# The last projection of a two-block network by one level of Strassen's scheme: seven products for eight, in two passes over the depth

### What is the reference?

```python
def swiglu_ffn(h, w_ffn_in, w_ffn_out):          # h 512x1024, w_ffn_in 1024x5632, w_ffn_out 2816x1024
    gate, up = jnp.split(h @ w_ffn_in, 2, axis=-1)
    return (jax.nn.silu(gate) * up) @ w_ffn_out  # the last projection

# end of second_block
h = rmsnorm(x, pre_ffn_g[l]) * (1.0 + sc2) + sh2
y = swiglu_ffn(h, w_ffn_in[l], w_ffn_out[l])
x = x + ga2 * rmsnorm(y, post_ffn_g[l])
```

### What does the change do?

The 22 feature tiles are taken as 11 pairs, and 512 tokens as two halves of 256. With Strassen's scheme the 2 x 2 blocks (token half, feature tile of the pair) times (feature tile of the pair, column half) need seven block products instead of eight. The products are spread over two passes over the depth, since their sums don't fit in PSUM at once. The first pass takes four products in each of the 11 chunks (24 matmuls a chunk), the second three (18 matmuls a chunk), 462 matmuls together; each chunk of weights is loaded in both passes, 22 loads for 11.

VectorE forms the sums and differences of the activations (`gF`, under the first half of the feed-forward) and of the weights (`weight_sums`, two operations a chunk, in `raw` before the split). The four activation factors of the first pass are split under the first half of the feed-forward (`pair_lo`), the three of the second pass (`rest_hi`, `rest_lo`, 768 columns) during the projection. A chunk of the second pass is split over 1536 of its 2048 columns. A fourth slot for weights lies where `hL` was: from the fourth chunk of the projection on, a chunk is loaded when the chunk four before it is done. The banks of the first pass are copied or added into `parts` during the second. At the end the halves are put together on VectorE, part of the scaling is done on GpSimd, and the token tiles end in the order 2, 3, 0, 1. Some semaphores are merged to free numbers.

```diff
-N_CHUNKS = C_DOWN2 + FT // 2
+PAIRED = FT // 2
+C_REST = C_DOWN2 + PAIRED
+N_CHUNKS, N_LOADS = C_REST, C_REST + PAIRED
...
+RING4 = C_DOWN2 + 2
+def slot_of(c):
+    return c % SLOTS if c < RING4 else (0, 3, 1, 2)[(c - RING4) % 4]
+def loads_up_to(c):
+    return sum(slot_of(x) == slot_of(c) for x in range(c + 1))
+assert [slot_of(RING4 - x) for x in (3, 2, 1)] == [0, 1, 2]
+PAIR_W = HALF_L = 256
+T_SUM, T_LOW, T_DIFF, T_HIGH, T_LAST, T_ROW1, T_ROW2 = range(7)
+W_A11, W_A21, W_A12, W_A22 = range(4)
...
+        gH = over("gH", [P, PAIRED, 4, PAIR_W], U + 56 * KB, R)
+        pair_at = [U + 7 * KB * q for q in range(8)] + [HALF_AT] + [H0 - 16 * KB + 7 * KB * q for q in range(2)]
+        gF = [over(f"gF{q}", [P, 7, PAIR_W], at) for q, at in enumerate(pair_at)]
+        gL = [over(f"gL{q}", [P, 7, PAIR_W], at, R) for q, at in enumerate(pair_at)]
+        parts, gained = over("parts", [P, TT, 7 * PAIR_W], U), over("gained", [P, TT, 7 * PAIR_W], U + 28 * KB)
+        raw3, WH3 = over("raw3", [P, CH], H0 + 16 * KB), over("WH3", [P, CH], H0 + 24 * KB, R)
+        WL3 = over("WL3", [P, CH], H0 + 16 * KB, R)
...
             def load_chunk(c):
-                if c >= SLOTS:
-                    sp.wait_ge(s.mm_done, 16 * (c - SLOTS + 1))
-                sp.dma_start(raw[:, c % SLOTS, :], weights[c]).then_inc(raw_in[c % SLOTS], 16)
+                sp.wait_ge(s.mm_done, 16 * (c - (SLOTS if c <= RING4 else SLOTS + 1) + 1))
+                sp.dma_start(raw_of(c), weights[c if c < C_REST else c - PAIRED]).then_inc(raw_in[slot_of(c)], 16)
...
-            pool.wait_ge(s.mm_done, 16 * C_DOWN2)
+            pool.wait_ge(s.mm_done, 16 * (C_DOWN2 + 4))
             pool.dma_start(x_tok[:, :, :], x_rows.rearrange("(t p) c -> p t c", p=P)).then_inc(s.rows_in, 16)
+            pool.wait_ge(s.rows_in, 32)
+            for t in range(TT):
+                pool.wait_ge(s.row_ready, t + 1)
+                nc.gpsimd.tensor_tensor(piece(gained, t, 1), piece(parts, t, 1), gpB[:, CW:D], mult)\
+                    .then_inc(s.gain_row1, 1)
...
             def split_hi(c, width=CH):
-                slot = c % SLOTS
-                act.wait_ge(raw_in[slot], 16 * (c // SLOTS) + 16)
-                A(WH[:, slot, 0:width], raw[:, slot, 0:width], ACT.Copy).then_inc(s.hi_done, 1)
+                if c >= C_DOWN2:
+                    act.wait_ge(s.w_sum, 2 * (c - C_DOWN2) + 2)
+                else:
+                    act.wait_ge(raw_in[slot_of(c)], 16 * loads_up_to(c))
+                A(hi_of(c, 0, width), raw_of(c, 0, width), ACT.Copy).then_inc(s.hi_done, 1)
...
-                A(tA[:, j, :], bank[2 * (t % 3)][:, :], ACT.Silu).then_inc(s.ffn_silu, 1)
-                act.wait_ge(s.bank_free, B_UP2 + 2 * t + 2)
-                A(GH[:, t, :], tB[:, j, :], ACT.Copy).then_inc(s.ffn_hi, 1)
+                A(scratch[:, j, :], bank[2 * (t % 3)][:, :], ACT.Silu).then_inc(s.ffn_silu, 1)
+                if j:
+                    act.wait_ge(s.ffn_mul, FT + 3 * (t // 2) + 3)
+                    A(gH[:, t // 2, :, :], gF[t // 2][:, 0:4, :], ACT.Copy).then_inc(s.ffn_hi, 1)
             pin_ln_exp()
-            for q in range(FT // 2 - 2):
-                split_hi(C_DOWN2 + q + 2)
-            for i in range(2 * TT):
-                t, half = divmod(i, 2)
-                act.wait_ge(s.y_done, i + 1)
-                A(scratch[:, half, :], bank[i][:, :], ACT.Square, accum_out=ysum[:, i:i + 1]).then_inc(s.yy_ready, 1)
-                if half:
-                    act.wait_ge(s.yy_ready, 3 * KT + i + 1)
-                    act.wait_ge(s.y_scaled, 3 * KT + 3 * t + 1)
-                    own.link(A(yscale[:, t:t + 1], ysum[:, i:i + 1], ACT.Ln, bias=ybias[:, t:t + 1], scale=1.0 / D))
-                    A(yscale[:, t:t + 1], yscale[:, t:t + 1], ACT.Exp, scale=-0.5).then_inc(s.root_ready, 1)
+            def rest_hi(q):
+                act.wait_ge(s.mm_done, 16 * (C_DOWN2 + q) + 16)
+                A(gH[:, q, 0:3, :], gF[q][:, 4:7, :], ACT.Copy).then_inc(s.ffn_hi, 1)
+            def keep(n, banks, t, half):
+                act.wait_ge(s.y_done, n)
+                for x in range(2):
+                    A(piece(parts, t + x, half), bank[banks + x][:, :], ACT.Copy).then_inc(s.copied, 1)
+            for i in range(2 * PAIRED - 2):
+                if i == PAIRED + 1:
+                    keep(1, 6, 2, 1)
+                    keep(2, 2, 0, 0)
+                    keep(3, 4, 0, 1)
+                split_hi(C_DOWN2 + i + 2, split_width(C_DOWN2 + i + 2))
+                if 2 <= i < PAIRED + 2:
+                    rest_hi(i - 2)
+            def row_square(n, t, half, src):
+                if n >= 2:
+                    act.wait_ge(s.yy_ready, 3 * KT + n - 1)
+                A(scratch[:, n % 2, :], src, ACT.Square, accum_out=ysum[:, 2 * t + half:2 * t + half + 1])                    .then_inc(s.yy_ready, 1)
+            for t in range(TT):
+                act.wait_ge(s.row_ready, t + 1)
+                row_square(t, t, 1, piece(parts, t, 1))
+            for n, t in enumerate((2, 3, 0, 1)):
+                if t >= 2:
+                    act.wait_ge(s.row_ready, t + 3)
+                    row_square(TT + n, t, 0, bank[t][:, :])
+                else:
+                    act.wait_ge(s.row_ready, 7 + t)
+                    row_square(TT + n, t, 0, piece(parts, t, 0))
+                act.wait_ge(s.yy_ready, 3 * KT + 5 + n)
+                act.wait_ge(s.y_scaled, 3 * KT + BIAS_AT[t])
+                own.link(A(yscale[:, t:t + 1], ysum[:, 2 * t:2 * t + 1], ACT.Ln, bias=ybias[:, t:t + 1], scale=1.0 / D))
+                A(yscale[:, t:t + 1], yscale[:, t:t + 1], ACT.Exp, scale=-0.5).then_inc(s.root_ready, 1)
...
             def split_lo(c, width=CH):
-                slot = c % SLOTS
                 dve.wait_ge(s.hi_done, c + 1)
-                TT_(WL[:, slot, 0:width], raw[:, slot, 0:width], WH[:, slot, 0:width], sub).then_inc(s.lo_done, 1)
+                TT_(lo_of(c, 0, width), raw_of(c, 0, width), hi_of(c, 0, width), sub).then_inc(s.lo_done, 1)
+            def weight_sums(c):
+                dve.wait_ge(raw_in[slot_of(c)], 16 * loads_up_to(c))
+                a11, a21 = raw_of(c, CW * W_A11, CW * W_A11 + CW), raw_of(c, CW * W_A21, CW * W_A21 + CW)
+                a12, a22 = raw_of(c, CW * W_A12, CW * W_A12 + CW), raw_of(c, CW * W_A22, CW * W_A22 + CW)
+                if c < C_REST:
+                    TT_(a21, a21, a22, add).then_inc(s.w_sum, 1)
+                    TT_(a12, a11, a22, sub).then_inc(s.w_sum, 1)
+                else:
+                    TT_(a21, a21, a11, add).then_inc(s.w_sum, 1)
+                    dve.wait_ge(s.w_sum, 2 * (c - C_DOWN2) + 1)
+                    TT_(quarters(c, 0, 3, 2), quarters(c, 0, 3, 2), quarters(c, 2, 4), add).then_inc(s.w_sum, 1)
...
+            def pair_lo(q):
+                dve.wait_ge(s.ffn_hi, FT + q + 1)
+                TT_(gL[q][:, 0:4, :], gF[q][:, 0:4, :], gH[:, q, :, :], sub).then_inc(s.ffn_lo, 1)
             for t in range(FT):
                 j = t % 2
+                if t >= FT - 2:
+                    weight_sums(C_UP2 + t + 2)
                 if t:
                     split_lo(C_UP2 + t + 2)
                 if 1 <= t <= KT:
                     if t > 4:
                         dve.wait_ge(s.rows_out, 64 * (t - 3))
                     V.transpose(xB[:, (t - 1) % 4, :], xT[:, t - 1, :]).then_inc(s.turned, 1)
+                q = t // 2
+                if t == 2 * 8:
+                    dve.wait_ge(s.rows_out, 64 * (KT + 1))
                 dve.wait_ge(s.ffn_silu, FT + t + 1)
                 dve.wait_ge(s.mm_done, done(C_UP2 + t, 1, 2))
-                TT_(tB[:, j, :], tA[:, j, :], bank[2 * (t % 3) + 1][:, :], mult).then_inc(s.bank_free, 2)
-                dve.wait_ge(s.ffn_hi, FT + t + 1)
-                TT_(GL[:, t, :], tB[:, j, :], GH[:, t, :], sub).then_inc(s.ffn_lo, 1)
-
-            for q in range(FT // 2 - 2):
-                split_lo(C_DOWN2 + q + 2)
+                TT_(gF[q][:, 1 + j:4 + j:2, :], scratch[:, j, :].rearrange("p (h c) -> p h c", h=2),
+                    bank[2 * (t % 3) + 1][:, :].rearrange("p (h c) -> p h c", h=2), mult).then_inc(s.bank_free, 2)
+                if j:
+                    dve.wait_ge(s.bank_free, B_UP2 + 2 * t + 2)
+                    TT_(gF[q][:, T_ROW1:T_ROW2 + 1, :], gF[q][:, T_LOW:T_DIFF + 1, :], gF[q][:, T_HIGH:T_LAST + 1, :],
+                        add).then_inc(s.ffn_mul, 1)
+                    TT_(gF[q][:, T_SUM, :], gF[q][:, T_LOW, :], gF[q][:, T_LAST, :], add).then_inc(s.ffn_mul, 1)
+                    dve.wait_ge(s.ffn_mul, FT + 3 * q + 2)
+                    TT_(gF[q][:, T_DIFF:T_HIGH + 1, :], gF[q][:, T_DIFF:T_HIGH + 1, :], gF[q][:, T_LOW:T_LAST + 1:3, :],
+                        sub).then_inc(s.ffn_mul, 1)
+                elif t:
+                    pair_lo(q - 1)
+            pair_lo(PAIRED - 1)
+            def rest_lo(q):
+                dve.wait_ge(s.ffn_hi, FT + PAIRED + q + 1)
```

(210 more changed lines are left out.)

### What did one profiled run look like?

How to read it: one execution, slowest core, us unless ns; L and a number is a source line. 1 busy time by engine, 2 the same in 40 slices (tenths; PEclk the granted TensorE clock), 3 DMA queues, 4 the chain that set the end, 5 groups by cost and what they waited for, 6 DMA issues and landing times.

```text
span 1346.8 us, 15738 instructions
## 1 busy us (share of the span) xinstructions
PE 1327.9 (99%) x6461; PEld 1077.6 (80%) x6461; DVE 901.4 (67%) x1126; ACT 526.4 (39%) x747; POOL 83.8 (6%) x148
## 2 busy tenths in 40 slices
PE   7999999999999999999999999999999999999998
PEld 4799688778888888887888777778878888888886
DVE  4787878988777777678758899766875433332224
ACT  4552444344334443222422666774333222222112
POOL 0000001000000001010000100000002220000000
PEclk9999999999999999999999999999999999999999
DMA  9543046324445555654123211112224332224331
GB/s 390 191 141 126 17 155 220 125 78 175 163 162 196 171 183 186 217 202 173 71 94 98 90 64 63 63 63 96 98 86 131 116 115 94 94 98 161 107 104 63
DMA packets 32887, 176.47 MB, mean 131 GB/s; under 512 B 4128, under 2 KB 4400, under 8 KB 17840
## 3 DMA queue, kind: packets, MB, share of 16 engines
q1 hardware_dynamic: 19440, 128.78, 26.7%
q0 software_dynamic: 13376, 46.69, 10.8%
HBM read 171.26 MB, written 4.20 MB: 130 GB/s over the span
## 4 chain that ended last, share of the span: by engine, by line
PE 90%; DVE 5%; issue 2%; ACT 2%; DMA 2%; SPq 0%; DVEq 0%; ACTq 0%
PE bank L1475 27%; PE bank L1477 26%; PE bank L1476 26%; PE bank L1814 2%; PE bank L1815 2%; PE bank L1820 2%; PE bank L1680 1%; DMA adaf<-ada 1%; PE bank L2010 1%; PE bank L1980 1%; DVE WL L830 1%; DVE sums L1174 1%; PE bank L1998 1%; PE bank L1997 1%; DMA raw<-weights 1%
## 5 line engine op out<-in xcount | busy, mean ns | idle before, releaser
L1475 PE MATMUL bank<-hH,WH 128*128 128x512 f32 x992 | 390.1, 393 | 0.9 <-DVE WL L830 0.6
L830 DVE TENSOR_TENSOR WL<-raw,WH 128x2048 fp32r<-128x2048 f32 x103 | 234.5, 2278 | 230.2 <-ACT WH L372 230.2
L1477 PE MATMUL bank<-hH,WL 128*128 128x512 f32 x992 | 386.4, 390 | 0.0
L1476 PE MATMUL bank<-hL,WH 128*128 128x512 f32 x992 | 386.2, 389 | 0.0
L372 ACT ACTIVATE WH<-raw 128x2048 fp32r<-128x2048 f32 x106 | 201.5, 1904 | 237.3 <-DMA raw<-weights 237.3
L1475 PEld LDWEIGHTS bank<-hH,WH 128*128 128x128 f32 x992 | 186.3, 188 | 42.6 <-issue 3.3
L1477 PEld LDWEIGHTS bank<-hH,WL 128*128 128x128 f32 x992 | 186.2, 188 | 39.6
L1476 PEld LDWEIGHTS bank<-hL,WH 128*128 128x128 f32 x992 | 186.3, 188 | 37.6 <-issue 0.2
L859 DVE SCALAR_TENSOR_TENSOR ada_acc<-ada_half,csil,ada_acc 128x1024 f32<-128x1024 f32 x70 | 89.7, 1281 | 6.4 <-DMA ada_half<-ada_later 3.8
L1307 DVE SCALAR_TENSOR_TENSOR cacc<-uT,vec,cacc 128x511 f32<-128x511 f32 (+29 forms) x120 | 83.3, 755 | 0.0
L335 POOL DMA_DIRECT2D ada_half<-ada_later x80 | 42.4, 530 | 571.8 <-DVE ada_acc L859 333.4
(11 more groups left out here) (333 smaller groups left out, 2075.1 us busy)
## 6 DMA issues: line engine op xcount, KB each, us to landing
raw<-weights SPq DMA_DIRECT2D x108, 1024.0 KB, 4.9
ada_half<-ada_later POOLq DMA_DIRECT2D x80, 512.0 KB, 4.4
adaf<-ada SPq DMA_DIRECT2D x8, 1024.0 KB, 19.8
xT<-x_t SPq DMA_DIRECT2D x4, 512.0 KB, 5.7
x_rows<-xB POOLq DMA_DIRECT2D x32, 64.0 KB, 2.2
x_tok<-x_rows POOLq DMA_DIRECT2D x1, 2048.0 KB, 10.9
out_t<-x_tok SPq DMA_DIRECT2D x8, 256.0 KB, 2.0
ctxT<-ctx_t SPq DMA_DIRECT2D x1, 1024.0 KB, 28.6
```

The costliest lines, as they stand in the source:

```text
L830: TT_(WL[:, slot, 0:width], raw[:, slot, 0:width], WH[:, slot, 0:width], sub).then_inc(s.lo_done, 1)
L1475: mm(o, lh, rh, start=start, stop=False, skip_group_check=skip)
L1476: mm(o, lh, rl, start=False, stop=False, skip_group_check=skip)
L1477: return mm(o, ll, rh, start=False, stop=stop, skip_group_check=skip)
```

### How long did it take before?

| | |
|---|---|
| time, median of 3 runs | 1348.56 us (1347.37 to 1348.98) |
| span of the profiled execution | 1346.8 us |
| TensorE (PE) busy | 1327.9 us, 99% |
| VectorE (DVE) busy | 901.4 us, 67% |
| ScalarE (ACT) busy | 526.4 us, 39% |
| chain that ended last | PE 90%, DVE 5%, issue 2%, ACT 2%, DMA 2% |
| granted TensorE clock, all 40 slices | 0.9 or more |
| a weight chunk of 1024 KB, from issue to landing | 4.9 us (median of 108) |

### What was predicted before the run?

TensorE bounds the old projection, 125 us in all; changed, the preparation chain does: last chunk ready at 136 us, then 16.5 us of ending, 152.5 us together, 27 us longer. Forecast 1375 us, range 1365 to 1384.

### Did it help?

Run time went up by 2.0%.

The kernel with the change takes 1376.45 us (median of 4 runs, 1374.94 to 1376.62) against 1348.24 us before (median of 4). The ratio is 1.020, 95% interval 1.0186 to 1.0214: 28 us slower. The forecast was 1375 us.

A forecast was written before the change was run, and what follows sets the result against it.

The forecast's parts named there:

- serial chain: Projection, VectorE and ScalarE: issue order chains sums, high parts and low parts, 7.6 us an iteration against TensorE's 5.4.
- The saving on TensorE: Projection: 462 matmuls instead of 528 at 0.227 us each, 104.7 us for 119.7, 15 us less.
- The ending: After the last chunk is ready: 24 matmuls, about twelve VectorE operations, four scaled additions, ScalarE's root and store: 16.5 us.
- The preparation of one chunk: Projection: 7.6 us in the first pass; in the second 7.2 for the first four chunks, then 5.35.
- hand-overs: Passing work between VectorE and ScalarE in a chunk's preparation: 0.2 us, included in the 7.6 us an iteration.
- The rival: Projection: VectorE's some 90 us overlap under TensorE's 104.7, only the ending's some 5 us paid: 1339 us; chance faster 0.06.

### Why was the prediction right?

**The main cause: the order of the two queues.** The forecast was 1375 us, 27 us slower, and 1376.5 us were measured, 28 us slower. The change was predicted slower because each chunk's preparation is a serial chain across two in-order engines, and a chunk now gives TensorE only 5.4 or 4.1 us of matmuls to hide it, where it gave 10.9. That was right. VectorE formed the sums, stood 2.71 us until ScalarE had made the weights' high part and, behind it, the high part of the second pass's factors, and only then made both low parts: 7.08 us a chunk, where TensorE needs 5.4. With VectorE's low part of the factors moved one iteration (one chunk) later, and nothing else, the iteration fell to 5.48 us and the kernel from 1376.5 to 1362.6 us. With the copies of the finished banks also moved forward it took 1356.1 us, and with the sums also one chunk ahead 1350.4 us, against 1348.9 before. So of the 28 us lost, 26 came back by putting the same operations in another order, their number and size unchanged.

**The saving on TensorE.** 528 matmuls became 462, 15 us at 0.227 us each. The profile shows the 66 records less, and none of the time: the low part of the last chunk was ready at 1356.5 us, 135.2 us after the projection's first matmul at 1221.3 us; the forecast, added up chunk by chunk along the chain, was 136. Seen from TensorE, the projection took 141 us instead of 119.7, though its matmuls at full clock are worth 104.7.

**The ending.** From the last chunk's low part to the end of the kernel 16.5 us were forecast and 16.6 us passed (1356.5 to 1373.1). After the last matmul it is 10.6 us instead of 5.3, so 5.2 us of the loss (from the unrounded times) is the longer combination of the halves on VectorE. This is read from the trace; no experiment changed this part.

**Two errors of size that cancelled.** The preparation of one chunk was put at 7.6 us in the first pass and 7.2 us in the first four chunks of the second, and measured 7.08 and 6.77. The prediction added recorded durations, 7.4 us, and 0.2 us for hand-overs. But four times in a chunk the next operation on an engine starts 0.08 to 0.10 us before the record of the one ahead ends, and the two hand-overs cost 0.03 and 0.04 us. Over eleven chunks that made the forecast 5.4 us too long. Against it, two stalls were not foreseen. ScalarE's six copies of the first pass's banks stood late in its queue, TensorE was idle 14.0 us for them, the fifth chunk of the second pass was loaded late, and VectorE waited 4.4 us for it. And GpSimd's scaling slowed VectorE by about 1.4 us (a sum took 1.77 us for 0.68, a low part 2.10 for 1.75). Together 5.8 us. The total was right to 1.5 us partly by this luck; the mechanism was right without it.

**The gap of 14 us that cost little.** The largest idle stretch of TensorE looked like the fault and was not. With the copies made early, and the gap gone, the kernel took 1374.6 us, 1.9 us less by the medians, with intervals that overlap. The chunks still came at VectorE's pace, so a TensorE without the gap only waited for each of them in turn. What the gap had really cost, by the profile, was the 4.4 us that VectorE waited for a load held up by it. In the profiled execution with the early copies 2.5 us of those went again: the granted clock was 0.74 in the last stretch, and VectorE waited that much longer for the last products. Why the clock fell there and not in the changed kernel, which had the same pause of 3.5 us before the same matmuls, is open.

**The rival.** The strongest way to the other side was that VectorE's work, about 90 us, fits under TensorE's 104.7 us, so that overlap would leave only the longer ending: 1339 us. The order of the queues ruled it out for this kernel. With the order mended (both moves, and the sums one chunk ahead) it was still not reached, 1350.4 us: measured from the projection's first matmul TensorE then ended after 117.0 us instead of 104.7, while VectorE was 99% busy in the second half of its second pass (19.79 of 20 us). An average load under the limit hid a pass in which it is over it: two sums of 0.7 and 1.2 us, a low part of 1.75 us, in its first chunks one of 0.95 us and in four chunks 1.2 to 1.4 us of combination, against 4.1 us of matmuls. 12.3 us lost along the projection, most of it in that pass, and 5.2 us in the ending are more than the 15 us saved. The other suspect, the weights loaded twice, is weak: with the two moves alone and the same 22 loads VectorE waited for no load inside the projection. With the sums ahead it waited 14.3 us there, but 10.6 us of that in the first pass, where TensorE had at most 2.4 us of waits in the first 60 us.

The recorded sizes agree with the page "VectorE: DVE Perf Modes" of the Trainium skill, section on the TRN2 errata: it gives an fp32 `tensor_tensor` (N + 151) / 0.96 ns for 512 and 2048 columns. An estimate by it for the sizes here is 957 ns for 768 columns and 1757 for 1536; the trace has 958 and 1750 to 1760 where GpSimd is quiet.

### What carries over to other kernels?

A scheme that saves matmuls shortens the time in which each tile's preparation can hide. Before counting the saving, follow one tile through the in-order queues of the helping engines, hand-over by hand-over, and compare the length of that loop, not the busy time, with the matmuls it must cover. When two engines pass work back and forth, let each make in this turn what the other needs in the next, and don't take the largest idle stretch of the matmul engine for the cause before asking what the next tile would have waited for.

### What did the runs show of the hardware that was not expected?

GpSimd's multiplications slowed VectorE. Timeline of the kernel after, VectorE and GpSimd:

```profile
1331.69 4.05 POOL L412 TENSOR_TENSOR gained<-parts,gpB 128x512 f32<-128x512 f32 x2 [87.02 <-DVE parts L1587]
1332.50 2.10 DVE L913 TENSOR_TENSOR WL<-raw,WH 128x1536 fp32r<-128x1536 f32 x1 [0.36 <-ACT WH L425]
...
1334.52 1.77 DVE L924 TENSOR_TENSOR raw<-raw 128x512 f32<-128x512 f32 x1
```

A subtraction of 1536 columns took 2.10 us beside it instead of 1.75, a sum of 512 columns 1.77 us instead of 0.68, and GpSimd's second multiplication, from 1332.9 us, 2.80 us where the others took about 1.3 us. All of them read two operands from SBUF. During GpSimd's later pair, 1358.57 to 1361.13 us, VectorE's operations had one operand in PSUM and kept their 0.68 or 0.69 us. The page "SBUF — State Buffer" of the Trainium skill, section "SBUF: two separate sides", says that a VectorE operation with two SBUF inputs and a GpSimd operation that reads SBUF take a shared pair of ports in turn, as an exclusive lock. These rows agree: the subtraction, started at 1332.50 us under the first multiplication, ended 0.35 us late, about as long as that one still ran; the second multiplication, started under the subtraction, lasted 1.5 us longer than the others; and the sum, started under the second, was done 0.55 us after the end of it.

The granted clock fell to half after the idle stretch of 13.95 us, which cost twelve matmuls 0.2 us more each, some 2.5 us in all. The length of one pause does not tell what the clock will do. Before the last chunk TensorE paused for 3.52 us in the changed kernel and for 3.51 us in the one with early copies, with nearly the same pauses before it (1.97 and 0.8 us, in both). The matmuls behind were 0.23 us apart in the first kernel; in the second, twelve of them were 0.43 us apart.
